# A gate row multiplied into each expert output ahead of its rounding, instead of into the scattered sum

## The diff under test

VectorE multiplies each half (128x512) of an expert output by the row g2 in its PSUM bank, before ScalarE rounds it; ScalarE waits for that product (semaphore `y_gated`) where it waited for TensorE. There are 11 expert outputs of two halves in each layer. After the last scatter VectorE adds the four quarters of the banks to x; the four products there, and GpSimd's two additions, are gone. TensorE waits for x's other half only within the overflow branch.

```diff
# GpSimd
-                for nh in range(2):
-                    e.wait_ge(S("moe_o"), 2 * l + nh + 1)
-                    x = quarter(0, nh)
-                    e.tensor_tensor(x, x, acc[:, 0, nh * 512:(nh + 1) * 512], ALU.add).then_inc(S("moe_xp"), 1)
# ScalarE
-                def down(u, k, at, bs=(2, 3), y=yg):
+                def down(u, k, bs=(2, 3), y=yg):
                     for nh, b in enumerate(bs):
-                        if nh == 0:
-                            e.wait_ge(S("y_0"), down_n(l, u, k))
-                        else:
-                            e.wait_ge(S("used"), at + 1)
+                        e.wait_ge(S("y_gated"), 2 * (down_n(l, u, k) - 1) + nh + 1)
                         e.activation(y[0][:, nh * 512:(nh + 1) * 512], banks[b][:, :], ACT.Copy).then_inc(S("yg_hi"), 1)
# VectorE
-                def down(u, k, bs=(2, 3), y=yg):
+                def down(u, k, at, bs=(2, 3), y=yg):
+                    if (u, k) == (0, 0):
+                        e.wait_ge(S("mod"), 16 + 8 * l)
+                    for nh, b in enumerate(bs):
+                        if nh == 0:
+                            e.wait_ge(S("y_0"), down_n(l, u, k))
+                        else:
+                            e.wait_ge(S("used"), at + 1)
+                        tt(banks[b][:, :], banks[b][:, :], gate_row[:, nh * 512:(nh + 1) * 512], ALU.mult
+                           ).then_inc(S("y_gated"), 1)
                     for nh, b in enumerate(bs):
                         hi, lo = (x[:, nh * 512:(nh + 1) * 512] for x in y)
                         e.wait_ge(S("yg_hi"), 2 * (down_n(l, u, k) - 1) + nh + 1)
...
-                gate_row = gbc[:, 1, :]
-                e.wait_ge(S("mod"), 16 + 8 * l)
                 for i in range(4):
                     th, nh = i % 2, i // 2
-                    o, x = acc[:, th, nh * 512:(nh + 1) * 512], quarter(th, nh)
+                    x = quarter(th, nh)
                     e.wait_ge(S("moe_out"), 4 * l + i + 1)
-                    ins = tt(o, banks[4 + i][:, :], gate_row[:, nh * 512:(nh + 1) * 512], ALU.mult)
-                    if th:
-                        own.did(ins)
-                        own.see()
-                        tt(x, x, o, ALU.add).then_inc(S("moe_xv"), 1)
-                    else:
-                        ins.then_inc(S("moe_o"), 1)
+                    tt(x, x, banks[4 + i][:, :], ALU.add).then_inc(S("moe_xv" if th else "moe_xp"), 1)
```

More of the change, by code:

```diff
@@ L1044, in moe @@
                             act_split(e, ahead, i)
-                        down(0, 0, W.where["ex_w2", (l, PAIRS[0][1]), 256, 0])
+                        down(0, 0)
                     else:
@@ L1069, in moe @@
                             act_split(e, ahead, i)
-                        down(0, 1, end)
+                        down(0, 1)
                     else:
@@ L1073, in moe @@
                         act_split(e, ahead, was["ex_w2", 0])
-                        down(u - 1, 0, was["ex_w2", 0])
+                        down(u - 1, 0)
                     act_split(e, ahead, at["ex_w3", 0] - 1)
@@ L1079, in moe @@
                         act_split(e, ahead, was["ex_w2", 1])
-                        down(u - 1, 1, was["ex_w2", 1])
+                        down(u - 1, 1)
                     act_split(e, ahead, at["ex_w1", 1] - 1)
@@ L1087, in moe @@
                         act_split(e, ahead, was["ex_w2", 2])
-                        down(u - 1, 2, was["ex_w2", 2])
+                        down(u - 1, 2)
                     act_split(e, ahead, at["ex_w3", 1] - 1)
@@ L1103, in moe @@
                         act_split(e, ahead, at["ex_w2", 0])
-                        down(u, 0, at["ex_w2", 0])
+                        down(u, 0)
                     else:
@@ L1114, in moe @@
                 act_split(e, ahead, at["ex_w2", 1], stop)
-                down(end, 1, at["ex_w2", 1])
+                down(end, 1)
                 act_split(e, ahead, at["ex_w2", 2] - 2, stop)
                 act_split(e, ahead, at["ex_w2", 2], stop)
-                down(end, 2, at["ex_w2", 2], (0, 1), ygs)
+                down(end, 2, (0, 1), ygs)
                 overflow(l)
@@ L1740, in gated @@
                     stt(muf, muf, gg[:, column:column + 1], banks[1][:, :], ALU.mult, ALU.mult).then_inc(S("moe_u"), 1)
+                gate_row = gbc[:, 1, :]
                 gathered(0, 0, (2, 3))
@@ L1758, in moe @@
                             split_to(i)
-                        down(0, 0)
+                        down(0, 0, W.where["ex_w2", (l, PAIRS[0][1]), 256, 0])
                     else:
@@ L1788, in moe @@
                             split_to(i)
-                        down(0, 1)
+                        down(0, 1, end)
                     else:
@@ L1792, in moe @@
                         split_to(was["ex_w2", 0])
-                        down(u - 1, 0)
+                        down(u - 1, 0, was["ex_w2", 0])
                     split_to(at["ex_w3", 0] - 1)
@@ L1799, in moe @@
                         split_to(was["ex_w2", 1])
-                        down(u - 1, 1)
+                        down(u - 1, 1, was["ex_w2", 1])
                     split_to(at["ex_w1", 1] - 1)
@@ L1813, in moe @@
                         split_to(was["ex_w2", 2])
-                        down(u - 1, 2)
+                        down(u - 1, 2, was["ex_w2", 2])
                     split_to(at["ex_w3", 1] - 1)
@@ L1823, in moe @@
                         split_to(at["ex_w2", 0])
-                        down(u, 0)
+                        down(u, 0, at["ex_w2", 0])
                     else:
@@ L1836, in moe @@
                 split_to(at["ex_w2", 1], stop)
-                down(end, 1)
+                down(end, 1, at["ex_w2", 1])
                 split_to(at["ex_w2", 2] - 2, stop)
                 split_to(at["ex_w2", 2], stop)
-                down(end, 2, (0, 1), ygs)
-                gate_row = gbc[:, 1, :]
-                e.wait_ge(S("mod"), 16 + 8 * l)
+                down(end, 2, at["ex_w2", 2], (0, 1), ygs)
                 for i in range(4):
                     th, nh = i % 2, i // 2
-                    o, x = acc[:, th, nh * 512:(nh + 1) * 512], quarter(th, nh)
+                    x = quarter(th, nh)
                     e.wait_ge(S("moe_out"), 4 * l + i + 1)
-                    ins = tt(o, banks[4 + i][:, :], gate_row[:, nh * 512:(nh + 1) * 512], ALU.mult)
-                    if th:
-                        own.did(ins)
-                        own.see()
-                        tt(x, x, o, ALU.add).then_inc(S("moe_xv"), 1)
-                    else:
-                        ins.then_inc(S("moe_o"), 1)
+                    tt(x, x, banks[4 + i][:, :], ALU.add).then_inc(S("moe_xv" if th else "moe_xp"), 1)
                 e.wait_ge(S("flag"), l + 1)
                 with e.If(e.value_load(flag[0:1, 0:1])):
-                    e.wait_ge(S("moe_xp"), 2 * l + 2)
+                    e.wait_ge(S("moe_xv"), 2 * l + 2)
                     u = region(8192, 4, T)
@@ L2686, in moe @@
                 with e.If(e.value_load(flag[0:1, 0:1])):
+                    e.wait_ge(S("moe_xp"), 2 * l + 2)
                     e.wait_ge(S("moe_xv"), 2 * l + 2)
```

## The program it belongs to

```python
def run_block(args):
    tok, g, e = args
    xb = h2[tok]
    y = (jax.nn.silu(xb @ w1[e]) * (xb @ w3[e])) @ w2[e]
    return y * g[:, None]
# layer of the first block, its end
ffn = moe(h.reshape(bsz * seq, d), router_w, router_b, ex_w1[layer], ex_w3[layer], ex_w2[layer])
x = x + g2 * ffn        # g2: a row of 1024 values, the same for all tokens
```

## Where the time went without the edit

| | before |
|---|---|
| time, median of 3 runs | 1894.76 us (1894.34 to 1895.43) |
| the profiled execution, its own time | 1894.78 us |
| its span in the trace | 1892.9 us |
| PE busy | 1813.8 us (96%) |
| DVE (VectorE) busy | 1182.2 us (62%) |
| ACT (ScalarE) busy | 964.5 us (51%) |
| POOL (GpSimd) busy | 45.8 us (2%) |
| DMA, mean over the span | 241 GB/s |

### Profiler output for the unedited kernel

The page is one execution under the profiler, slowest core; times in us unless marked ns, Lnnn a source line. Parts: engine busy times, 40 slices in busy tenths (PEclk is TensorE's granted clock), DMA queues, the critical chain, the costliest instruction groups (busy, mean ns, idle before and its releaser), DMA issues.

```text
span 1892.9 us, 26418 instructions
## 1 busy us (share of the span) xinstructions
PE 1813.8 (96%) x10857; PEld 1493.0 (79%) x10857; DVE 1182.2 (62%) x1633; ACT 964.5 (51%) x1329; POOL 45.8 (2%) x54
## 2 busy tenths in 40 slices
PE   6989899999899999999899999999999999999998
PEld 3946687765587786665899977899999998789997
DVE  2796786755477886474555555665556555556555
ACT  3453675554476675464444456544444444655443
POOL 0000010000000100000000000000000000000000
PEclk8989999999899999999899999999999999999999
DMA  9749789999977699999455553455555555435550
GB/s 351 250 173 339 268 328 341 369 397 370 337 263 282 227 338 360 363 375 395 171 194 178 187 192 127 137 187 189 180 177 180 195 182 195 155 113 178 184 194 34
DMA packets 209321, 456.97 MB, mean 241 GB/s; under 512 B 8848, under 2 KB 20776, under 8 KB 209192
## 3 DMA queue, kind: packets, MB, share of 16 engines
q1 hardware_dynamic: 206416, 451.76, 67.3%
q10 hardware_dynamic: 2776, 3.43, 0.5%
HBM read 454.10 MB, written 1.05 MB: 240 GB/s over the span
## 4 chain that ended last, share of the span: by engine, by line
PE 83%; DVE 6%; ACT 5%; DMA 4%; issue 1%; SPq 1%; POOL 0%; ACTq 0%; DVEq 0%; POOLq 0%
PE bank L362 81%; DMA raw<-in_ex_w 2%; PE bank L2219 2%; DVE arena L1393 2%; DVE rest L733 1%; ACT round L716 1%; SPq L676 1%; DMA raw<-in_mod_w 1%; DVE arena L1385 1%; DMA raw<-in_ffn_w_up 1%; ACT arena L849 0%; ACT arena L1170 0%; DVE small L1385 0%; ACT arena L1274 0%; ACT hTh L883 0%
## 5 line engine op out<-in xcount | busy, mean ns | idle before, releaser
L733 DVE TENSOR_TENSOR rest<-raw,round 128x1024 fp32r<-128x1024 f32 x616 | 720.2, 1217 | 286.1 <-ACT round L716 285.2
L716 ACT ACTIVATE round<-raw 128x1024 fp32r<-128x1024 f32 x616 | 613.7, 1049 | 358.8 <-PE bank L362 332.4
L362 PE MATMUL bank<-hTh,round 128*128 128x256 f32 x1600 | 456.3, 285 | 5.9 <-DVE rest L733 3.0
L362 PE MATMUL bank<-hTl,round 128*128 128x256 f32 x1600 | 454.1, 284 | 0.0
L362 PE MATMUL bank<-hTh,rest 128*128 128x256 f32 x1600 | 454.0, 284 | 0.0
L362 PEld LDWEIGHTS bank<-hTh,round 128*128 128x128 f32 x1600 | 308.3, 193 | 12.6 <-issue 7.5
L362 PEld LDWEIGHTS bank<-hTl,round 128*128 128x128 f32 x1600 | 308.4, 193 | 1.2 <-issue 0.5
L362 PEld LDWEIGHTS bank<-hTh,rest 128*128 128x128 f32 x1600 | 308.4, 193 | 0.0
L362 PE MATMUL bank<-round,hTh 128*128 128x512 f32 x400 | 160.4, 401 | 7.4 <-DVE hTl L1385 3.1
L362 PE MATMUL bank<-round,hTl 128*128 128x512 f32 x400 | 156.2, 390 | 0.0
L362 PE MATMUL bank<-rest,hTh 128*128 128x512 f32 x400 | 156.0, 390 | 0.0
(11 more groups left out here) (244 smaller groups left out, 2156.1 us busy)
## 6 DMA issues: line engine op xcount, KB each, us to landing
raw<-in_ex_w SPq DMA_DIRECT2D x192, 1024.0 KB, 7.9
raw<-in_mod_w SPq DMA_DIRECT2D x48, 1024.0 KB, 8.8
raw<-in_ffn_w_gate SPq DMA_DIRECT2D x44, 1024.0 KB, 5.1
raw<-in_ffn_w_up SPq DMA_DIRECT2D x44, 1024.0 KB, 5.1
raw<-in_ffn_w_down SPq DMA_DIRECT2D x44, 1024.0 KB, 4.8
raw<-in_w_in SPq DMA_DIRECT2D x20, 1024.0 KB, 5.1
raw<-in_ev_in_w SPq DMA_DIRECT2D x10, 1024.0 KB, 12.3
raw<-in_od_in_w SPq DMA_DIRECT2D x8, 1024.0 KB, 8.5
```

The lines of the kernel that those rows point to most:

```text
L362: return e.matmul(o, l, r, start=start, stop=stop, skip_group_check=True)
L716: e.activation(hi[:, h], raw[:, h], ACT.Copy).then_inc(S("hi"), 1)
L733: e.tensor_tensor(lo[:, h], raw[:, h], hi[:, h].bitcast(F32), ALU.subtract).then_inc(S("lo"), 1)
```

## A guess before measuring

TensorE was taken to set the pace in the expert stages, the splitting engines close behind. Stalls of 5.6 and 3 us, ends zero, made +8.6, discounted some 40% to +5: 1899.8 us, range 1894.5 to 1905.

## On the chip

The kernel now needs 0.56% more time.

| | before | after |
|---|---|---|
| time, median of 6 runs | 1894.99 us (1894.07 to 1895.43) | 1905.48 us (1900.11 to 1909.44) |
| ratio after to before | | 1.0056, 95% interval 1.0044 to 1.0068 |
| the profiled execution, its own time | 1894.78 us | 1900.11 us |
| its span in the trace | 1892.9 us | 1898.2 us |
| PE busy | 1813.8 us | 1819.7 us |

The changed kernel is slower by 0.56%, and the whole interval lies above 1. Its trace is of its quickest execution, 5.3 us of span above the one of before.

The account below looks back on a forecast made before the run.

Parts of the forecast that it names:

- The pauses at the reused bank: Expert stages, twice a layer: VectorE's second rest ends later, 429.18 to about 431.2, stalling TensorE's transpose about 1.4 us; 5.6 in all.
- The pushed-back gated product: Expert stages, at 267 us, once in each layer: VectorE's gated product, which TensorE awaits, comes about 1.5 us later; 3 in all.
- the discount of 40% for weight transfers: Expert stages: weight transfers limit parts of them, so they absorb some 40% of the summed +8.6 us, leaving +5.
- The ends: Layer ends: about 2 us off VectorE's chain to x, against 1.4 us of added products and TensorE's probable branch; counted zero.
- The strongest case against: Whole kernel: transfers hide all stalls and both layer ends shorten by 2 us, giving 1891 us; chance of faster 0.08.

## Looking back

### Why the prediction was right in its places and failed in its discount

**The main cause.** Four of the eleven expert outputs of each layer have a consumer on TensorE, or values queued behind them on VectorE, that left almost no slack: 0.7 us or none. The product by the row g2 ahead of the rounding pushes them past it, because product (0.62 us), rounding (0.61) and rest now follow one another where the rounding used to be done in time. In a later measurement on one chip the kernel with the products left out at these four alone took 1893.93 us, against 1894.32 for the kernel before (ratio 0.9995, interval 0.9975 to 1.0016); with the products there alone 1900.80 (1.0034, 1.0015 to 1.0052); with all of them 1902.72 (1.0042, 1.0022 to 1.0061).

**The pauses at the reused bank were predicted at 4 x 1.4 us.** Twice in each layer TensorE transposes into a bank that holds an expert output, and so needs VectorE's rest of that output. The prediction let this rest end 2.0 us later, against 0.7 us of slack. The place was right: the transpose that followed VectorE's rest by 0.7 us before now waits for it in all four cases. The size was half: counted from transpose to transpose, the stretches up to it grew by 0.93 and 0.72 us in the first layer and 0.71 and 0.73 in the second, 3.1 together. Counted in the same way the rest moved by 1.35 to 1.6 us only, because VectorE's second product ran while ScalarE rounded the first half.

**The pushed-back gated product was predicted at 1.5 us, once a layer.** These are the hidden values that VectorE gates behind an expert output and TensorE then transposes. Measured 1.4 and 0.9: the stretches of 22.8 and 22.7 us up to that transpose became 24.1 and 23.6.

**The step that failed is the discount of 40% for weight transfers that would absorb the pauses.** By it the predicted sum of 8.6 us became 5. Within the expert stages the pauses were not absorbed. Those above add up to 5.4 us, and the stages grew by 4.1 and 2.4, 6.5 us; against the kernel with no products, on one chip, they were 6.7 us longer with all. The queue that starts the weight transfers waited for TensorE alone there, 191.7 us in the 250 from 240 to 490 us before and 198.6 after: TensorE frees the slots, so that a pause of TensorE holds up the transfers behind it too, and the DMA share fell from 0.98 to 0.96 in both stages. Nor did the first layer's end give the pauses back. It was 3.3 us shorter than in the trace of before, but in the later measurement, side by side on one chip, it took 33.54 us with all products and 33.52 with none. Of the 3.3 us 1.5 lie in a transfer of the next stage's weights, which took 12.6 us in the trace of before and 11.0 to 11.1 in the five others, with pauses or without.

**The ends were counted as zero.** In the second layer the end costs 1.3 us: VectorE is still splitting the next stage's weights until 905.26 us, and the product then comes ahead of the rounding of the last output, so that TensorE waits 4.4 us for it instead of 3.1. Of this 0.9 us is left at the next projection's first matmul, which follows the first transposes after 2.3 us instead of 2.7. The shorter chain to x, 0.7 us behind the last scatter, saves nothing there, because TensorE resumes some 3.6 us after its last scatter (3.55 in the changed kernel, 3.85 before) in any case. The prediction called the 3.85 a pause with no wait shown; its row names VectorE's x, which was complete 0.9 us before the end of it. But with no product at all, and x complete earlier, TensorE still resumed 3.67 us after its last scatter and 2.94 after x was complete. That this time is the way around the skipped overflow code is my reading; the trace shows only that no wait ends it. The Trainium skill, "Runtime: NRT & Kernel Launch", "Instruction fetch mechanics", says that a taken branch to a place outside the fetched window stalls until its page has been brought in; the 3.55 us of "issue" would agree, and no run here took the branch away.

**The sum, and what stays open.** The traced execution, the quickest of six, is 5.3 us longer than that of before: 6.5 in the stages and 1.3 at the second end, less 1.3 in the first end and the stretch behind it, less 1.0 in the second block, and less 0.15 ahead of the stages. Only the first two are shown to come from the products, 7.8 us, of which 0.4 comes back right behind the second end; that the total lies near the forecast of 5 is luck, with the pauses and the discount both too large. The medians differ by 10.5 us in the first measurement (1905.48 against 1894.99, interval 8.3 to 12.9) and by 8.4 in the later one (interval 4.2 to 11.6). The later interval holds the 7.8 us; in the first measurement at least 0.5 us is not placed by any trace. Part of the differences goes with the granted clock: of the 31 executions of the kernel before in the later measurement the nine with a mean granted clock of 0.979 of full speed or less took 1898.40 to 1902.48 us and the others 1890.15 to 1896.59, and the changed kernel's ten were 7.0 us longer on average than those of before at the same mean clock. A trace shows how such time is lost away from the change: in an execution of 1899.16 us with products at seven outputs (that kernel's median is 1893.93) the part behind the first block took 992.1 us instead of 984.6. Whether the changed kernel meets such stretches more often, and why, wasn't tried.

**The strongest case against** was that transfers hide all pauses and both ends get 2 us shorter. No transfer hid the pauses inside a stage, and the second end got longer. At the first layer's end the five traces with the shorter chain to x are 2.4 to 3.3 us shorter than the one trace of before, 1.5 of it in the transfer named above and none of it waiting for x. With no products the whole kernel took 1893.93 us against 1894.32, with an interval from 5.9 us less to 2.1 more, so that a small gain from the shorter end alone is neither shown nor excluded.

### What to carry to other kernels

An operation put ahead of a handoff costs nothing where its consumer comes much later, and its delay less the slack where the consumer follows soon. Of these 44 products 28 cost nothing that the runs could tell (ratio 0.9995, interval 0.9975 to 1.0016) and 16 made the loss, so look up each consumer's slack and not the engine's busy share. Where the pacing engine itself frees the slots of the transfers, as here, don't count on the transfers to absorb its pauses: at a DMA share of 0.98 the stages grew by 6.5 us for 5.4 us of pauses. Before shortening a chain at the end of a stage, see whether the engine behind it has something else to get through, and for how long.

### What the hardware showed that I had not expected

The granted clock can fall to the lower level for some 14 us in the middle of the second block, far from any change, in one execution and not in another. Ten-microsecond windows of the kernel before:

```profile
1660.00:1670.00 10.00, 8.60 (x68) 6.67 (x67) 5.61 (x23) 6.84 (x21) 0.00 (x0) 1.00 0.08 32
1670.00:1680.00 10.00, 10.00 (x58) 8.69 (x58) 5.37 (x9) 5.93 (x12) 0.69 (x1) 1.00 0.06 7
```

and of the kernel with products at seven outputs, whose source there is the same:

```profile
1660.00:1670.00 10.00, 8.60 (x51) 6.69 (x51) 4.11 (x17) 6.03 (x18) 0.00 (x0) 0.76 0.00 1
1670.00:1680.00 10.00, 10.00 (x42) 8.97 (x42) 3.28 (x5) 4.30 (x8) 0.69 (x1) 0.56 0.00 0
```

At 0.76 and 0.56 of full clock, the latter near the lower of the two levels, TensorE is as busy with fewer matmuls (93 instead of 126). It fell there behind a wait of 1.40 us for VectorE (L1396); the kernel before has the same wait of 1.40 us in these windows, and its clock stayed at 1.00.

An addition of 128x512 to x took VectorE 1.10 to 1.27 us where GpSimd added to x at the same time, and each of the four ended 0.55 to 0.56 us after GpSimd's did. From the banks with GpSimd idle it took 0.69 us; in the residual of the mixer the same form from SBUF took 0.69 as well. The Trainium skill, "VectorE: DVE Perf Modes", "The TRN2 errata", gives 691 ns for an fp32 sum of 512 elements: the trace agrees for the latter two, and the products in place in PSUM took as long (0.69 to 0.70 us each).
